# Two column groups of an input projection as pairs of blocks with seven quarter products

**Trace summary.** The page is one execution under the profiler, slowest core; times in us unless marked ns, Lnnn a source line. Parts: engine busy times, 40 slices in busy tenths (PEclk is TensorE's granted clock), DMA queues, the critical chain, the costliest instruction groups (busy, mean ns, idle before and its releaser), DMA issues.

```text
span 3097.7 us, 51981 instructions
## 1 busy us (share of the span) xinstructions
PE 2979.1 (96%) x21821; PEld 2832.0 (91%) x21821; DVE 1372.5 (44%) x1747; ACT 1090.0 (35%) x1414; POOL 207.6 (7%) x231
## 2 busy tenths in 40 slices
PE   6999999999999999999999999899999999999897
PEld 5999999998999999999999999888998989899786
DVE  7545555544544544544542232443444444344432
ACT  5444444433332332332331122343334343343422
POOL 0000000001010010010000012100000000000121
PEclk9999999999999999999999999899999999999999
DMA  3333333333333333333362222322222222222322
GB/s 147 125 125 124 124 120 118 119 147 115 124 131 104 115 127 107 121 118 107 112 242 95 88 89 81 124 91 84 85 77 82 88 71 88 85 77 82 124 95 81
DMA packets 49936, 337.76 MB, mean 109 GB/s; under 512 B 6528, under 2 KB 7680, under 8 KB 14240
## 3 DMA queue, kind: packets, MB, share of 16 engines
q1 hardware_dynamic: 34704, 244.99, 22.8%
q0 software_dynamic: 14912, 90.91, 7.9%
q10 hardware_dynamic: 208, 0.14, 0.0%
HBM read 292.82 MB, written 43.19 MB: 108 GB/s over the span
## 4 chain that ended last, share of the span: by engine, by line
PE 93%; DVE 3%; issue 1%; ACT 1%; DMA 0%; ACTq 0%; POOL 0%; DVEq 0%; POOLq 0%; PEldq 0%
PE mm L1344 78%; PE ax L1344 6%; PE ax L1468 3%; PE ax L1521 3%; PE mm L1409 1%; PE ax L1624 1%; DVE xl L876 1%; DVE w_lo L864 1%; PE mm L1377 0%; PE ax L1677 0%; PE ax L1377 0%; DVE rtmp L888 0%; DVE vn L959 0%; ACT w_hi L498 0%; PE ax L1445 0%
## 5 line engine op out<-in xcount | busy, mean ns | idle before, releaser
L1344 PE MATMUL mm<-xh,w_hi 128*128 128x264 f32 (+1 forms) x5920 | 1366.6, 301 | 43.2 <-DVE xl L876 29.5
L1344 PE MATMUL mm<-xl,w_hi 128*128 128x264 f32 (+1 forms) x5920 | 1358.8, 300 | 0.0
L1344 PE MATMUL mm<-xh,w_lo 128*128 128x264 f32 (+1 forms) x5920 | 1355.7, 300 | 0.0
L1344 PEld LDWEIGHTS mm<-xh,w_hi 128*128 128x128 f32 x5920 | 951.2, 189 | 85.8 <-issue 32.7
L1344 PEld LDWEIGHTS mm<-xh,w_lo 128*128 128x128 f32 x5920 | 946.8, 189 | 33.1
L1344 PEld LDWEIGHTS mm<-xl,w_hi 128*128 128x128 f32 x5920 | 947.5, 189 | 31.4
L864 DVE TENSOR_TENSOR w_lo<-w_raw,w_hi 128x2048 fp32r<-128x2048 f32 x225 | 515.3, 2290 | 534.8 <-ACT w_hi L498 534.8
L498 ACT ACTIVATE w_hi<-w_raw 128x2048 fp32r<-128x2048 f32 x225 | 430.7, 1914 | 456.8 <-PE mm L1344 456.8
L1145 DVE TENSOR_TENSOR h<-h,mm 128x528 f32 (+1 forms) x32 | 22.5, 704 | 234.3 <-PE mm L1344 227.1
L422 POOL TENSOR_TENSOR rtmp<-rtmp,sq 128x528 f32<-128x528 f32 (+1 forms) x32 | 85.3, 2665 | 457.5 <-ACT sq L704 328.6
L634 ACT ACTIVATE ot<-mm 128x528 f32<-128x528 f32 x32 | 19.5, 611 | 228.1 <-PE mm L1344 216.4
(11 more groups left out here) (243 smaller groups left out, 2932.8 us busy)
## 6 DMA issues: line engine op xcount, KB each, us to landing
w_raw<-in_weights_dram SPq DMA_DIRECT2D x225, 1024.0 KB, 4.9
xc_scratch<-xc POOLq DMA_DIRECT2D x32, 264.0 KB, 5.1
qk_scratch<-qkv POOLq DMA_DIRECT2D x8, 1056.0 KB, 4.2
qk_whole<-qk_scratch POOLq DMA_DIRECT2D x8, 1056.0 KB, 5.3
xc_load<-xc_scratch POOLq DMA_DIRECT2D x8, 1056.0 KB, 5.7
y_scratch<-yb POOLq DMA_DIRECT2D x32, 264.0 KB, 2.6
y_in<-y_scratch POOLq DMA_DIRECT2D x2, 4224.0 KB, 16.0
v_scratch<-vn POOLq DMA_DIRECT2D x8, 1024.0 KB, 4.2
```

The lines of the kernel that those rows point to most:

```text
L1344: i = pe.matmul(ps[:, at:at + n], w, v[:, t0:t0 + n], start=first and k == 0, stop=last and k == 2)
```

**Old kernel.**

| | before |
|---|---|
| time, median of 3 | 3103.53 us |
| profiled execution | 3099.22 us, span 3097.7 us |
| granted TensorE clock, mean | 0.991 |
| TensorE matmul busy | 2979.1 us (96%), 21821 instructions |
| VectorE busy | 1372.5 us (44%) |
| ScalarE busy | 1090.0 us (35%) |
| GpSimd busy | 207.6 us (7%) |
| chain of waits that ended last | TensorE 93%, VectorE 3%, issue 1%, ScalarE 1% |
| weight blocks of 1 MB loaded | 225, 4.9 us from issue to landing |

**Computes.**

```python
h = jnp.concatenate([meta, x], axis=1)
h = h + _mlstm_mixer(_rmsnorm(h, a_norm), ...)     # layer A
h = h + _fox_mixer(_rmsnorm(h, b_norm), ...)       # layer B
return _rmsnorm(h, final_norm)[:, N_META:]

def _mlstm_mixer(xn, ...):
    proj = xn @ w_in                               # 528x2048 @ 2048x12288
    x_m, o_pre, z = jnp.split(proj, 3, axis=-1)
    x_c = jax.nn.silu(_causal_conv(x_m, conv_w, conv_b))   # 4 taps
    q, k = x_c @ w_q, x_c @ w_k                    # per head
    v = x_m @ w_v                                  # per head
    ...                                            # gates, mLSTM per head
    h = h * jax.nn.sigmoid(o_pre)
    h = h * lax.rsqrt(jnp.mean(h * h, axis=-1, keepdims=True) + EPS) * head_norm
    y = (h + skip * x_c) * jax.nn.silu(z)
    return y @ w_out
```

**Modification.** The 28 x_m blocks of heads 1 to 7 and the 28 z blocks of heads 0 to 6 are taken out of A1 and A2 and put into a phase of their own behind the start, as 28 pairs of blocks, z and x_m pairs by turns. A pair's weights are cut into four quarters (half of the input features by one block), the activations into four quarters (half of the features by half of the tokens, `A11`, `A12`, `A21`, `A22`); with sums of quarters (`S1` to `S4` of the activations, made once by GpSimd in the start; four sums of weight quarters in each pair, made by VectorE) a pair needs seven products of quarters, of 8 tiles by 3 matmuls each, and seven sums of the products, which VectorE makes. Weights go by slots of half a block in a ring of four. The conv and silu of an x_m pair and the silu of a z pair are done while the next pair runs; x_m, x_c and silu(z) go to DRAM and are loaded again where they are used. The four x_m blocks of head 0 are made in the start as four ordinary blocks in eight steps. A1 has q, k, v and gates alone, A2 four o blocks a head, with the four z blocks of the last head behind it. A3 and layer B stay.

The diff, cut to its core:

```diff
+    HK = KT // 2
+    SLOT = HK * P
+    PRODUCTS = 7
...
+    PAIRS = (AH - 1) * CT
+    PRODUCTS_ALL = HK + PRODUCTS * PAIRS
+    def prod(n, i):
+        return n * PRODUCTS + (HK + i)
+    def ring(c, i):
+        r = (PRODUCTS * c + HK + i) % 4
+        return r // 2, slice(r % 2 * SLOT, (r % 2 + 1) * SLOT)
     FT = AI // P
...
+        sp0 = ExitStack()
+        pad = [sb(f"pad{i}", [P, TAPS - 1 + T], scope=sp0) for i in range(4)]
+        res = [sb(f"res{i}", [P, T], scope=sp0) for i in range(2)]
...
+        raw = [w_raw[0][:, 0:SLOT], w_raw[0][:, SLOT:], w_raw[1][:, 0:SLOT], w_raw[1][:, SLOT:]]
+        conv = sq
+        t1c, wc, v5, u7 = rtmp[:, 0:HT], rtmp[:, HT:T], rstd[:, 0:HT], rstd[:, HT:T]
+        sums = [sq[0][:, 0:HT], sq[0][:, HT:T], sq[1][:, 0:HT], sq[1][:, HT:T]]
...
+        OPERANDS = (A11, S1, S2, A12, S3, S4, A22)
...
+                sp.dma_start(raw[j], slots[ds(s, 1)].rearrange("a p n -> (a p) n")).then_inc(raw_ready[j], 16)
+            def load_pair(n):
+                first = isinstance(n, int) and n == 0
+                for j, free in ((0, 1), (1, 4), (3, 5), (2, 6)):
+                    sp.wait_ge(slot_lo, HK - 3 + j if first else prod(n - 1, free) + 1)
+                    load_slot(n * 4 + (HK + j), j)
...
+            def s_sums(k):
+                x = xt0[k % 2]
+                pool.wait_ge(xt_ready, 2 * k + 2)
+                if k:
+                    pool.wait_ge(x_lo, 8 * k)
+                pool.tensor_tensor(sums[0], x[:, 1, :], x[:, 3, :], ALU.subtract).then_inc(s_ready, 1)
+                pool.tensor_tensor(sums[2], x[:, 0, :], x[:, 1, :], ALU.subtract).then_inc(s_ready, 1)
+                pool.wait_ge(s_ready, 4 * k + 1)
+                pool.tensor_tensor(sums[1], x[:, 0, :], sums[0], ALU.subtract).then_inc(s_ready, 1)
+                pool.wait_ge(s_ready, 4 * k + 3)
+                pool.tensor_tensor(sums[3], x[:, 2, :], sums[1], ALU.subtract).then_inc(s_ready, 1)
+            def store_xm(x, p, c):
...
+            def round_slot(n, c, i):
+                i, n, c = (i, n, c) if i < PRODUCTS else (i - PRODUCTS, n + 1, c + 1)
+                if i in (0, 3, 5):
+                    j = {0: 0, 3: 2, 5: 3}[i]
+                    act.wait_ge(raw_ready[j], n * 16 + 48)
+                elif i in (1, 4):
+                    j = {1: None, 4: 1}[i]
+                    act.wait_ge(t_pool, n * 2 + (1 if i == 1 else 2))
+                else:
+                    j = None
+                    act.wait_ge(t_dve, n * 2 + (1 if i == 2 else 2))
+                act.wait_ge(prod_done, prod(n, i) - 3)
+                r, cols = ring(c, i)
+                act.activation(w_hi[r][:, cols], tw[c % 2][:, :] if j is None else raw[j], ACT.Copy).then_inc(slot_hi, 1)
+            def round_first(s):
+                act.wait_ge(raw_ready[s % 4], 16 * (s // 4 + 1))
...
+            for k in range(HK):
+                act.wait_ge(xt_ready, 2 * k + 2)
+                for t, q in enumerate((A11, A21, A12, A22)):
+                    act.activation(q[0][:, k, :], xt0[k % 2][:, t, :], ACT.Copy).then_inc(x_hi, 1)
+                if k + 3 < HK:
+                    round_first(k + 3)
+                elif k + 3 == HK:
+                    round_slot(0, 0, 0)
+                act.wait_ge(s_ready, 4 * k + 4)
+                for t, q in enumerate((S1, S2, S3, S4)):
+                    act.activation(q[0][:, k, :], sums[t], ACT.Copy).then_inc(x_hi, 1)
+            for i in range(1, 3):
...
+            def low_slot(n, c, i):
+                i, n, c = (i, n, c) if i < PRODUCTS else (i - PRODUCTS, n + 1, c + 1)
+                src = {0: raw[0], 3: raw[2], 4: raw[1], 5: raw[3]}.get(i)
+                w, cols = ring(c, i)
+                dve.wait_ge(slot_hi, prod(n, i) + 1)
+                dve.tensor_tensor(w_lo[w][:, cols], tw[c % 2][:, :] if src is None else src,
+                                  w_hi[w][:, cols].bitcast(F32), ALU.subtract).then_inc(slot_lo, 1)
...
+            def t1_sum(n, c):
+                dve.wait_ge(raw_ready[0], n * 16 + 48)
+                dve.wait_ge(raw_ready[1], n * 16 + 48)
+                if isinstance(n, int) and n == 1:
+                    dve.wait_ge(x_lo, 8 * HK)
+                elif not (isinstance(n, int) and n == 0):
+                    dve.wait_ge(slot_lo, prod(n - 2, 6) + 1)
+                dve.tensor_tensor(tw[c % 2][:, :], raw[0], raw[1], ALU.add).then_inc(t_pool, 1)
+            def t3_sum(n):
+                dve.wait_ge(raw_ready[3], n * 16 + 48)
+                dve.wait_ge(t_pool, n * 2 + 1)
+                dve.tensor_tensor(raw[1], raw[1], raw[3], ALU.add).then_inc(t_pool, 1)
+            def t_sum(n, c, second):
+                j, i = (2, 2) if second else (3, 1)
+                dve.wait_ge(raw_ready[j], n * 16 + 48)
+                dve.wait_ge(slot_lo, prod(n, i) + 1)
+                dve.tensor_tensor(tw[c % 2][:, :], tw[c % 2][:, :], raw[j], ALU.add).then_inc(t_dve, 1)
...
+            for k in range(HK):
+                x = xt0[k % 2]
+                if k > 1:
+                    dve.wait_ge(x_lo, 8 * (k - 1))
+                for t in range(2):
+                    gain = C_AN + t * HK + k
+                    dve.scalar_tensor_tensor(out=x[:, 2 * t:2 * t + 2, :], in0=x0[:, 2 * t:2 * t + 2, k, :],
+                                             scalar=par[:, gain:gain + 1], in1=two(rstd[:, :]),
+                                             op0=ALU.mult, op1=ALU.mult).then_inc(xt_ready, 1)
+                if k == 0:
+                    low_first(2)
+                for t, q in enumerate((A11, A21, A12, A22)):
+                    dve.wait_ge(x_hi, 8 * k + t + 1)
+                    dve.tensor_tensor(q[1][:, k, :], x[:, t, :], q[0][:, k, :].bitcast(F32), ALU.subtract).then_inc(x_lo, 1)
+                if k + 3 < HK:
+                    low_first(k + 3)
+                elif k + 3 == HK:
+                    low_slot(0, 0, 0)
+                for t, q in enumerate((S1, S2, S3, S4)):
+                    dve.wait_ge(x_hi, 8 * k + 4 + t + 1)
+                    dve.tensor_tensor(q[1][:, k, :], sums[t], q[0][:, k, :].bitcast(F32), ALU.subtract).then_inc(x_lo, 1)
+            t1_sum(0, 0)
+            low_slot(0, 0, 1)
+            t_sum(0, 0, False)
...
+            def finish_tile(n, x, p, c):
+                dve.wait_ge(th_ready, n * 2 + (4 + 2 - p))
+                src = conv[p][:, :] if x is not None else pad[c + p][:, TAPS - 1:]
+                dve.scalar_tensor_tensor(out=res[p][:, :], in0=res[p][:, :], scalar=1.0, in1=src,
+                                         op0=ALU.add, op1=ALU.mult).then_inc(tile_done[p], 1)
+            def c21(n, c):
+                dve.wait_ge(prod_done, prod(n, 6) + 1)
+                dve.wait_ge(c11_ready, n + 1)
+                dve.wait_ge(wv_ready, n * 3 + 3)
+                dve.tensor_tensor(pad[c % 2 * 2][:, TAPS - 1 + HT:], ax[1][:, 0:HT], u7, ALU.add).then_inc(c21_ready, 1)
...
+            def pair(n, c, half):
+                more = not (isinstance(n, int) and n == PAIRS - 1)
+                early = isinstance(n, int) and n < 2
+                if early:
+                    jobs = [(n - 2, n, 2 * n)] + ([(0, None, 0)] if n == 1 else [])
+                else:
+                    jobs = [(n - 1, half + 1 if c % 2 == 0 else None, 2 - c % 2 * 2)]
+                job_n, x, pc = jobs[0]
+                if not (isinstance(n, int) and n == 0):
+                    c21(n - 1, c + 3)
+                low_slot(n, c, 3)
+                if x is not None:
+                    taps_tile(x, 1, pc, range(TAPS - 1))
+                t3_sum(n)
+                t_sum(n, c, True)
+                low_slot(n, c, 4)
+                if x is not None:
+                    taps_tile(x, 0, pc, range(2))
+                low_slot(n, c, 5)
+                if x is not None:
+                    taps_tile(x, 0, pc, range(2, TAPS - 1))
+                dve.wait_ge(prod_done, prod(n, 2) + 1)
+                dve.wait_ge(t1_ready, n + 1)
+                dve.tensor_tensor(wc, mm[0][:, BANK:BANK + HT], t1c, ALU.subtract).then_inc(wv_ready, 1)
+                dve.wait_ge(wv_ready, n * 3 + 1)
+                dve.tensor_tensor(v5, mm[1][:, 0:HT], wc, ALU.add).then_inc(wv_ready, 1)
+                low_slot(n, c, 6)
+                finish_tile(job_n, x, 1, pc)
+                if early:
+                    finish_tile(job_n, x, 0, pc)
+                dve.wait_ge(prod_done, prod(n, 3) + 1)
+                dve.wait_ge(tile_done[0], n + 1)
+                if c % 2:
+                    dve.wait_ge(xm_stored[0], n * 8 + 24)
+                elif isinstance(n, int) and n == 0:
+                    dve.wait_ge(xm_stored[0], 16)
+                dve.tensor_tensor(pad[c % 2 * 2][:, TAPS - 1:TAPS - 1 + HT], ax[0][:, 0:HT], t1c, ALU.add).then_inc(c11_ready, 1)
+                if more:
+                    low_slot(n, c, 7)
+                    t1_sum(n + 1, c + 1)
```

(264 more changed lines are left out.)

962 lines of the change are left out of this document (530 added, 432 removed).

**Effect.** The kernel now needs 2.3% less time.

The kernel takes 3032.05 us (median of four runs, 3031.41 to 3032.28) against 3102.3 us before, measured beside it. The ratio is 0.9773, with a 95% interval of 0.9756 to 0.9790: some 70 us less, where 3084 us was forecast and 3040 us was the lower end of the range.

A forecast was written before the change was run, and what follows sets the result against it. The prediction took TensorE to bound the kernel where the change acts, with VectorE on the edge. Pairs -56, start +27, and A1 and handovers +10 gave -19 us, so 3084 us, range 3040 to 3130 us.

The forecast's parts named there:

- The matmuls taken away: In the 28 pairs, seven products (168 matmuls, 20.6 us) replace two blocks (192, 23.5 us), removing 82 us of TensorE time.
- VectorE's list: In the pairs, VectorE's operations average 20.1 us; with gaps and in-order waits a pair takes 21.5 us, leaving 56 us gained.
- Gaps of the size that was added: In the pairs, gaps between dependent VectorE operations and waits for products lift its 20.1 us mean to 21.5 us a pair.
- The forecast way to slower: In the pairs, VectorE with its gaps sets the pace at 23.5 us; nothing pays for the start, about 3140 us.
- x_m pairs against z pairs: In the pairs, VectorE needs 22.4 us where an x_m pair is finished, otherwise 17.8 us; the ring of slots smooths them.
- The start: In the eight steps before the pairs, GpSimd's sums, rounding and low parts add 25 to 30 us.
- A step: In the start, four GpSimd sums of 1.33 us, three dependent, then rounding and low parts: some 9 us against 5.9 of matmuls.
- The row that was halved: GpSimd's earlier row, halved to estimate about 1.33 us for each sum of 264 columns in the start.
- A1, A2 and the handovers: A1 without x_m blocks hides less and phases hand over through DRAM, 10 us more; A2 still hides its attention.

**Why the prediction was right in direction and too small.**

The main cause of the measured 70 us is what was forecast as the largest term: seven products instead of eight in each of 28 pairs, on TensorE, which sets the pace. When the seventh product was computed twice, with all else as in the change, the kernel took 3108.55 us, 76.5 us more than the change and 7 us more than the kernel before, measured beside it.

- **The matmuls taken away, forecast as 82 us.** Right, and a little small. A pair takes 20.30 us and not 20.6, because a matmul takes 0.1208 us in the pairs; 56 blocks of 11.75 us, 658.0 us in all, became 571.6 us, 86.4 us less.
- **VectorE's list, forecast to stretch a pair to 21.5 us so that only 56 us of the gain would be left.** This is the step that failed, and 26 us, about half of the miss, are its own. The durations behind it were right: 1.22 us for 1024 columns, 0.43 us for 264, 0.77 us for a tap, 20.1 us in all. Wrong was to take their sum for the length of the list. Successive operations of VectorE overlap: in the change, two sums that last 1.22 us each begin 1.14 us apart.

```profile
369.65 1.22 DVE L1180 TENSOR_TENSOR w_raw<-w_raw 128x1024 f32<-128x1024 f32 x1
370.79 1.22 DVE L1187 TENSOR_TENSOR tw<-tw,w_raw 128x1024 f32<-128x1024 f32 x1
```

This was to be seen in the kernel before, where the next operation began 0.08 us before the end of three taps:

```profile
73.78 2.38 DVE L918 SCALAR_TENSOR_TENSOR conv<-xm_pad,par,conv 128x528 f32<-128x528 f32 x3
76.08 2.28 DVE L864 TENSOR_TENSOR w_lo<-w_raw,w_hi 128x2048 fp32r<-128x2048 f32 x1
```

So VectorE is busy for 18.9 us of a pair (93% of the time), not 20.1. Gaps of the size that was added, 1.4 us a pair, are there, but added to 18.9 us they end with TensorE's 20.3 us and not at 21.5. With three more sums of 1024 columns in each pair on VectorE a pair took 23.47 us, so the list as it is needs an estimated 19.8 us: it fits into 20.3 us, but barely, since one more such sum a pair cost 19.6 us in all. The forecast way to slower, VectorE at 23.5 us a pair, was reached only with the three more sums; the kernel then took 3121.53 us, 20 us more than before, where 37 us were forecast for that case.
- **x_m pairs against z pairs.** The forecast that the ring of four slots smooths the two fits: with VectorE made the pace by three more sums, pairs take 24.2 us while an x_m pair is finished and 22.7 us while a z pair is, which less the added 3.7 us is an estimated 20.5 and 19.0 us. The longer one exceeds TensorE's 20.3 us, and in the change every pair behind the first eight takes 20.30 us all the same.
- **The start, forecast at 25 to 30 us more.** That GpSimd's sums hold it up was right, the size twice too big: 14.5 us. Of these, 3.6 us are a later first matmul (32.2 against 28.6 us), some 7.4 us the eight steps, and 3.5 us a wait of TensorE before the first pair, until ScalarE has taken head 0's four blocks out of PSUM. A step was forecast at 9 us; they took 6.8 to 9.9 us, 7.9 in the mean, since all but the first of GpSimd's sums of 264 columns take 0.75 to 0.95 us and not 1.33. The forecast had only the chain from norm to GpSimd to rounding; GpSimd's sums also lengthen VectorE's own list, in which four low parts take 3.31 us beside them and 1.59 us when they are cut short, and no run tells the two apart. The row that was halved, 2665 ns for 528 columns, is mostly from stages where VectorE works beside it, and held the wait for VectorE; in A2 of the kernel before, with nothing of VectorE beside it, such a sum took 1.33 us:

```profile
L407 POOL TENSOR_TENSOR rtmp<-rtmp,sq 128x528 f32<-128x528 f32 x16 | 21.2, 1327 | 13.5 <-ACT sq L668 13.5
...
1815.48 2.29 DVE L864 TENSOR_TENSOR w_lo<-w_raw,w_hi 128x2048 fp32r<-128x2048 f32 x1 [1.11 <-ACT w_hi L498]
...
1816.14 2.82 POOL L422 TENSOR_TENSOR rtmp<-rtmp,sq 128x528 f32<-128x528 f32 x1 [9.00 <-ACT sq L704]
```

And the start before was not 47 us of matmuls but 55.1 us from the first matmul (28.6 us) to the end of the fourth block (83.7 us), since TensorE waited and ran slowly there too (0.22 us a matmul up to 40 us). With GpSimd's sums cut to an eighth of the columns the kernel took 3021.21 us, 10.8 us less.
- **A1, A2 and the handovers, forecast at 10 us more.** Measured 1.1 us, in which two larger things cancel. A1 was forecast to have less to hide behind, but its heads became shorter: a head takes 30.7 us; before it took 78.7 us with four blocks of 11.75 us in it, so 31.7 us without them. A head of A2 takes 64.4 us with four blocks, before 114.4 us with eight: 17.4 against 20.4 us without them, in which waits of TensorE for VectorE, 1.4 us a head, are gone; where the other 1.6 us went stays open. These 32 us are given back once, where the stages meet: 8.7 us of idle time between the last pair and A1, 4.0 and 2.0 us in its first head, 3.4, 2.7 and 8.8 us in the first head of A2, and matmuls at half speed behind such pauses. These shares are read from the traces and were not tried by a run of their own.

With the measured terms, the last of them for the stages from A3 on, whose cause was not traced, the sum is -86 + 14 + 1 + 3 = -68 us in the profiled executions, where -56 + 27 + 10 = -19 us was forecast.

That the four sums stay on VectorE is part of the result. With two of them on GpSimd the kernel took 3061.11 us, 29 us more, though VectorE then has 2.4 us less to do in each pair: its low parts last up to 3.4 instead of 1.2 us while GpSimd sums. The Trainium skill, in "SBUF — State Buffer", section "Who interferes with whom", says that "A DVE instruction with two SBUF inputs contends with a GpSimd instruction that reads SBUF". The trace agrees: low parts of the weight sums, with two inputs in SBUF, rose from 1.22 to 1.57 us in the mean and taps from 0.77 to 1.11 us, while sums that read one input from PSUM stayed at 0.43 us also where they met a GpSimd sum.

**What to carry to other kernels.**

A product left out pays in full as long as the engine that makes the sums for it keeps inside the period of the pair; take that engine's list by the distance between starts of successive operations, not by durations plus a guess for gaps, and test the room by adding one dummy operation. A busy share below 100% isn't room: here VectorE at 93% busy had an estimated 0.5 us in 20.3 left, 2.5%. Before moving work from VectorE to GpSimd, look whether both read SBUF at the same time, and take GpSimd's price from a stage where it runs alone.

**What the runs showed of the hardware.**

VectorE operations with two inputs in SBUF and GpSimd sums exclude each other for whole operations: a VectorE low part of 1.22 us that met a GpSimd sum of 2.38 us took 3.33 us, and in the kernel before a GpSimd sum that takes 1.33 us alone and met a low part of 2.29 us took 2.82 us. VectorE sums with one input in PSUM kept their 0.43 us beside GpSimd.

A pause of TensorE can cost more than itself. Behind the 8.7 us between the last pair and A1, the windows show the granted clock:

```profile
640.00:669.00 29.00, 29.00 (x242) 29.00 (x242) 22.14 (x31) 9.20 (x11) 0.00 (x0) 1.00 0.27 88
678.50:682.50 4.00, 3.97 (x18) 4.00 (x19) 2.96 (x3) 1.47 (x3) 1.07 (x2) 0.50 0.99 353
683.00:690.00 7.00, 7.00 (x60) 6.92 (x59) 2.09 (x4) 4.35 (x7) 0.00 (x0) 1.00 0.02 8
```

The first number behind GpSimd's count is the granted clock: 1.00 (2.4 GHz) in the last pairs, 0.50 (1.2 GHz) for the first 4 us after the pause, 18 matmuls at 0.22 us, then 1.00 again.
